# A two-block model on one core: GpSimd norms the attention's output, and the first half rows of the output projection stand one place earlier

## The edit

GpSimd does the norm's product in place of VectorE, in two pieces of 128x512, behind its last `first_inverse`; VectorE keeps the reciprocal and makes it before its first pair of turns. `attention_by_feature` waits for both pieces and stands on TensorE directly behind `to_state(0)`. ScalarE's high parts stand in front of `inverse(3, 1)`. VectorE's low parts are cut in two pairs: blocks 0 and 1 in front of the turns of the pair step (2, 2, 3, 1), blocks 2 and 3 behind `new_state(0)`. `half_row(0)` is cut into its two parts, which wait for two and for four low parts; the first stands in front of `from_state(1)`, and all later parts up to `half_row(6)` move one place ahead, so that nothing stands between `left_and_both(3, 5, 2, 5)` and `last_both(3)`.

```diff
@@ -606,6 +606,14 @@
                                   ALU.mult).then_inc(k.s["tt_first"], 1)
         pool.wait_ge(k.s["tt_first"], j + 1)
 
+    def attention_norm():
+
+        pool.wait_ge(k.s["o_fin"], 1)
+        for it in range(NCH):
+            o = k.att_o[:, it, :].rearrange("p (h q) -> p h q", h=8)
+            roots = k.small[:, 160 + 8 * it:168 + 8 * it].unsqueeze(2).to_broadcast([P, 8, 64])
+            k.nc.gpsimd.tensor_tensor(o, o, roots, ALU.mult).then_inc(k.s["o_fin"], 1)
+
     first_inverse(0)
     first_inverse(1)
     ahead = before_rwkv + 5
@@ -625,6 +633,7 @@
     pool.wait_ge(k.s["gains_made"], 3)
     first_inverse(2)
     first_inverse(3)
+    attention_norm()
     low_parts(ahead, k.total)
 
 
@@ -1247,7 +1256,7 @@
 
     def attention_by_feature():
 
-        pe.wait_ge(s["o_fin"], 1)
+        pe.wait_ge(s["o_fin"], 1 + NCH)
         pe.wait_ge(s["bc_ev"], 6)
         for b in range(AB):
             chunks = k.turn_bank[b // 2][:, (b % 2) * T:(b % 2 + 1) * T].rearrange("p (c t) -> p c t", c=NRC)
@@ -1640,7 +1649,7 @@
     def half_row(n, parts=slice(0, 2)):
 
         if n == 0:
-            pe.wait_ge(s["op_ready"], k.made["y_mix"].base + AB)
+            pe.wait_ge(s["op_ready"], k.made["y_mix"].base + 2 * parts.stop)
         elif n == 1:
             pe.wait_ge(s["tt_ev"], nth(3, 5))
         j = n // 2
@@ -1669,26 +1678,27 @@
     solve(0)
     left_and_both(3, 1, 2, 1)
     to_state(0)
+    attention_by_feature()
     left_and_both(2, 2, 3, 1)
-    attention_by_feature()
     left_and_both(3, 2, 2, 2)
+    half_row(0, slice(0, 1))
     from_state(1)
+    half_row(0, slice(1, 2))
     left_and_both(2, 3, 3, 2)
-    half_row(0)
+    half_row(2, slice(0, 1))
     solve(1)
     left_and_both(3, 3, 2, 3)
-    half_row(2, slice(0, 1))
+    half_row(2, slice(1, 2))
     to_state(1)
     left_and_both(2, 4, 3, 3)
-    half_row(2, slice(1, 2))
+    half_row(4, slice(0, 1))
     left_and_both(3, 4, 2, 4)
-    half_row(4, slice(0, 1))
+    half_row(4, slice(1, 2))
     from_state(2)
-    half_row(4, slice(1, 2))
+    half_row(6, slice(0, 1))
     left_and_both(2, 5, 3, 4)
-    half_row(6, slice(0, 1))
+    half_row(6, slice(1, 2))
     left_and_both(3, 5, 2, 5)
-    half_row(6, slice(1, 2))
     last_both(3)
     solve(2)
     state_first(2)
@@ -2557,19 +2567,16 @@
         v.wait_ge(s["o_sq"], 1)
         nv.tensor_reduce(sm[:, 128:144], squares.rearrange("p (g q) -> p g q", q=64), AX_X, ALU.add).then_inc(s["o_sq"], 1)
 
-    def attention_norm():
+    def attention_root():
 
         v.wait_ge(s["o_sqrt"], 1)
-        st.do(nv.reciprocal(sm[:, 160:176], sm[:, 144:160]))
-        st.settle()
-        o = k.att_o.rearrange("p a (h q) -> p (a h) q", h=8)
-        nv.tensor_tensor(o, o, sm[:, 160:176].unsqueeze(2).to_broadcast([P, 16, 64]), ALU.mult).then_inc(s["o_fin"], 1)
-
-    def attention_lows():
+        nv.reciprocal(sm[:, 160:176], sm[:, 144:160]).then_inc(s["o_fin"], 1)
+
+    def attention_lows(two):
 
         op = k.made["y_mix"]
-        for b in range(AB):
-            v.wait_ge(s["y_att_ev"], 2 * (b // 2) + 2)
+        v.wait_ge(s["y_att_ev"], 2 * two + 2)
+        for b in (2 * two, 2 * two + 1):
             nv.scalar_tensor_tensor(op.lo[:, b, :], k.turn_bank[b // 2][:, (b % 2) * T:(b % 2 + 1) * T],
                                     col(k, "attn_out_g_2", b), op.hi[:, b, :].bitcast(F32), ALU.mult,
                                     ALU.subtract).then_inc(s["op_ready"], 1)
@@ -2718,15 +2725,15 @@
     left_alone(2, 1)
     attention_sums()
     first_turned(3)
+    attention_root()
     for level in range(1, 5):
         between_levels(3, level, 2, level)
         if level == 1:
-            attention_norm()
-        elif level == 2:
-            attention_lows()
+            attention_lows(0)
         between_levels(2, level + 1, 3, level)
         if level == 1:
             new_state(0)
+            attention_lows(1)
         elif level == 3:
             new_state(1)
     left_alone(3, 5)
@@ -3401,8 +3408,8 @@
     attention_root()
     inverse(2, 1)
     outputs(0)
+    attention_highs()
     inverse(3, 1)
-    attention_highs()
     inverse(2, 2)
     right_side(1)
     inverse(3, 2)
```

## What the kernel has to compute

```python
z = _rmsnorm(h, mix_pre_g) @ w_in
y_att = _attention_group(z[..., :ATT_IN], cos, sin, attn_out_g)
y_rwkv = _rwkv7_group(z[..., ATT_IN:], ...)
mix = jnp.concatenate([y_att, y_rwkv], axis=-1) @ w_out
h = h + _rmsnorm(mix, mix_post_g)
```

## Baseline

| | |
|---|---|
| time, median of 3 runs | 1138.42 us (1138.2 to 1138.8) |
| the profiled execution: its own time, its span | 1138.04 us, 1136.2 us |
| instructions | 24343 |
| TensorE, weight loads | busy 1124.0 us (99%), 1047.0 us (92%) |
| VectorE, ScalarE, GpSimd | busy 542.5 us (48%), 634.2 us (56%), 916.9 us (81%) |
| granted clock of TensorE | 0.999 over the span |
| chain that ended last | PE 95%, DVE 2%, POOL 1%, ACT 1%, issue 1% |
| HBM | 167 GB/s over the span |

### Its profile

How to read it: one execution, slowest core, us unless ns; L and a number is a source line. 1 busy time by engine, 2 the same in 40 slices (tenths; PEclk the granted TensorE clock), 3 DMA queues, 4 the chain that set the end, 5 groups by cost and what they waited for, 6 DMA issues and landing times.

```text
span 1136.2 us, 24343 instructions
## 1 busy us (share of the span) xinstructions
PE 1124.0 (99%) x10090; PEld 1047.0 (92%) x10090; DVE 542.5 (48%) x1006; ACT 634.2 (56%) x1025; POOL 916.9 (81%) x709
## 2 busy tenths in 40 slices
PE   9999999999999999999999999999999999999998
PEld 9998999999998999999999999899988779999997
DVE  5542486642653223222754333477987556333333
ACT  6676675547744654454644444588765337444443
POOL 6987677875996999899699999788866046999994
PEclk9999999999999999999999999999999999999999
DMA  7656445655576666565465665565620035566552
GB/s 287 194 168 184 131 131 167 195 160 153 184 223 185 218 186 185 186 186 186 167 188 185 186 188 185 181 217 165 195 78 23 4 114 188 186 188 187 189 188 99
DMA packets 54302, 193.50 MB, mean 170 GB/s; under 512 B 6448, under 2 KB 7344, under 8 KB 53808
## 3 DMA queue, kind: packets, MB, share of 16 engines
q1 hardware_dynamic: 52464, 185.41, 52.4%
q10 hardware_dynamic: 1728, 6.53, 1.5%
HBM read 188.77 MB, written 1.05 MB: 167 GB/s over the span
## 4 chain that ended last, share of the span: by engine, by line
PE 95%; DVE 2%; POOL 1%; ACT 1%; issue 1%; DMA 0%; DVEq 0%; POOLq 0%; ACTq 0%
PE product L636 19%; PE product L638 19%; PE product L637 19%; PE bank L766 7%; PE bank L768 7%; PE bank L767 7%; PE product L1383 1%; PE product L1332 1%; PE bank L1338 1%; PE product L865 1%; PE product L794 1%; PE product L866 1%; PE product L867 1%; PE bank L823 1%; POOL weight_lo L584 1%
## 5 line engine op out<-in xcount | busy, mean ns | idle before, releaser
L584 POOL TENSOR_TENSOR weight_lo<-raw_ring,weight_hi 128x512 fp32r<-128x512 f32 x684 | 891.9, 1337 | 186.9 <-ACT weight_hi L2770 173.0
L2770 ACT ACTIVATE weight_hi<-raw_ring 128x1024 fp32r<-128x1024 f32 x338 | 356.6, 1059 | 354.4 <-DMA raw_ring<-in_ffn_gu 108.4
L636 PE MATMUL product<-operand_B_hi,weight_hi 128*128 128x256 f32 x1104 | 312.2, 283 | 0.2 <-POOL weight_lo L584 0.2
L638 PE MATMUL product<-operand_B_hi,weight_lo 128*128 128x256 f32 x1104 | 311.0, 282 | 0.0
L637 PE MATMUL product<-operand_B_lo,weight_hi 128*128 128x256 f32 x1104 | 310.6, 281 | 0.0
L636 PEld LDWEIGHTS product<-operand_B_hi,weight_hi 128*128 128x128 f32 x1104 | 207.9, 188 | 3.3 <-POOL weight_lo L584 0.4
L637 PEld LDWEIGHTS product<-operand_B_lo,weight_hi 128*128 128x128 f32 x1104 | 208.1, 188 | 3.1
L638 PEld LDWEIGHTS product<-operand_B_hi,weight_lo 128*128 128x128 f32 x1104 | 207.9, 188 | 0.0
L636 PE MATMUL product<-operand_A_hi,weight_hi 128*128 128x256 f32 x712 | 203.9, 286 | 0.1
L637 PE MATMUL product<-operand_A_lo,weight_hi 128*128 128x256 f32 x712 | 200.5, 282 | 0.0
L638 PE MATMUL product<-operand_A_hi,weight_lo 128*128 128x256 f32 x712 | 200.5, 282 | 0.0
(11 more groups left out here) (433 smaller groups left out, 1529.9 us busy)
## 6 DMA issues: line engine op xcount, KB each, us to landing
raw_ring<-in_w_in SPq DMA_DIRECT2D x95, 512.0 KB, 3.6
raw_ring<-in_ffn_gu SPq DMA_DIRECT2D x88, 512.0 KB, 3.5
raw_ring<-in_ffn_down SPq DMA_DIRECT2D x44, 512.0 KB, 3.5
raw_ring<-in_w_mlp_up SPq DMA_DIRECT2D x32, 512.0 KB, 3.5
raw_ring<-in_w_mlp_down SPq DMA_DIRECT2D x32, 512.0 KB, 3.5
raw_ring<-in_w_out SPq DMA_DIRECT2D x14, 512.0 KB, 3.7
raw_ring<-in_w_gmlp_v SPq DMA_DIRECT2D x8, 512.0 KB, 3.5
raw_ring<-in_w_branch_c SPq DMA_DIRECT2D x8, 512.0 KB, 3.6
```

The lines of the kernel that those rows point to most:

```text
L584: last = k.nc.gpsimd.tensor_tensor(k.wlo[:, slot, part], k.raw[:, slot, part], k.whi[:, slot, part].bitcast(F32), ALU.subtract)
L636: mm(ps, w_hi, op.hi[:, b, :], start=b == 0, stop=False)
L638: return mm(ps, w_lo, op.hi[:, b, :], start=False, stop=b == blocks - 1)
L2770: k.nc.scalar.activation(k.whi[:, slot, 0:w], k.raw[:, slot, 0:w], ACT.Copy).then_inc(k.s["hi_ready"], 1)
```

## A guess before measuring

TensorE was taken as the bound, busy 1124.0 of 1136.2 us, with holes in the stage read as code fetch. Terms 1.7 + 0.2 + 0.6 - 1.4 gave +1.1 us, forecast 1139.5 us, range 1137.4 to 1141.3.

## Timing with the edit

The kernel needs nearly the same time, 0.18% more.

The changed kernel took 1141.18 us in the median of 21 runs (1138.94 to 1142.31), the kernel before 1138.74 beside it (1137.84 to 1141.07): a ratio of 1.0018, 95% interval 1.0011 to 1.0024, which is +2.05 us (1.25 to 2.7). The forecast was "same", +1.1 us, 1139.5 us. The change is slower, clear of the noise, but by less than the 0.2% under which the prediction says "same"; the range, 1137.4 to 1141.3, holds the median, 0.1 us under its top.

What follows compares the result with a forecast made beforehand.

Steps and rivals of the forecast that it cites:

- The detour: TensorE waits before left_and_both(3, 2, 2, 2), as high and low parts delay VectorE's turns and ScalarE's copies: +1.7 us.
- The norm: Two GpSimd products of 1.27 us each end before to_state(0) does, margin 0.1 us, so no wait: 0.
- The split: half_row(0) on TensorE as two single parts of 0.89 us instead of one piece of 1.59: +0.2 us.
- the uncovered wait: last_both(3) waits for a copy that a half-row part had covered before: +0.6 us.
- The relief: Wide products among small ones, and the new wait letting code fetch get ahead once, shrink TensorE's holes: -1.4 us.
- "issue": Releaser shown for TensorE's holes inside steps of the stage, read as waiting for code; holes of 0.76, 1.23, 0.29 us.
- Behind the stage: After last_both(3) the order is unchanged and nothing is due by its own clock: no further change.
- A: Rival: code fetch keeps up and no hole is left in the stage: -0.7 us, 1137.7 us; chance 0.22.
- C: Rival: GpSimd needs twice 1.27 us a piece, so transposes come 2.4 us late: 1141.9 us; chance 0.05.
- B: Rival: holes only move to other products, no relief comes: +2.5 us, 1140.9 us; chance 0.20.

Runs made afterwards that it cites:

- Experiment 2: Changed kernel with VectorE's low parts 0 and 1 behind the turns of pair step (2, 2, 3, 1), not in front: ratio 1.0008 to the kernel before.
- experiment 7: Changed kernel: lows behind turns plus the fold, 0.9990; also high parts 2, 3 behind inverse(3, 1), 1.0002. Kernel before: half_row(0) cut, 0.9996; plus the fold, 0.9986.
- experiment 1: Kernel before with only the norm's two products moved to GpSimd, every other order as it was: ratio 0.9998.
- experiment 6: Changed kernel with y_norm(1)'s small product on VectorE folded into the subtraction behind it: ratio 1.0009 to the kernel before.
- experiment 5: Changed kernel with 16, 32 or 58 extra products ahead of first_left(2), moving the ends of code pages: 1139.0, 1141.13 and 1144.42 us, one run each.
- experiments 2 and 3: Experiment 2, and the changed kernel with both parts of half_row(6) back in their old places: the latter's ratio to the kernel before was 1.0018.
- experiment 4: Kernel before with 256 extra 64x64 products, four pages of code without a wait, ahead of first_left(2): 1158.55 us in a single run.
- the fold: Edit putting y_norm(1)'s mean factor 1/64 into the following subtraction, one VectorE instruction fewer: 1.0009 on the changed kernel alone.

## Looking back

### Why the prediction was right

**The detour, +1.7.** Right to a few hundredths: with the 1.10 us added, the low parts start at 881.90 (forecast 881.9), the turn at 882.69 (882.7), the copy ends at 883.60 (883.65), half_row(0) starts at 885.04 (885.0). Experiment 2 shows that VectorE's queue makes 0.7 to 0.9 us of it, experiment 7 that the last 0.7 us are the cover that went with the transposes.

**The norm, 0.** Right (experiment 1), by another size: two halves in 2.04 us, not 2.5. The prediction took the price from line 605 as "the same shape and operands in the same buffers"; but there the repeated operand runs through 64 values, here one factor stands for each 64. So the margin was 0.67 us (876.08 + 2.04 to the transposes at 878.80), not 0.1. In the run with 64 extra records, where GpSimd began later, the transposes waited 0.25 us for it.

**The split, +0.2, and the uncovered wait, +0.6.** Right: two single parts take 0.90 us each (883.94 to 884.84, 887.20 to 888.10), 0.2 more than 1.59; the wait is 0.57.

**The relief, -1.4.** This is the term that was mis-sized, and its reason failed in part. "issue" adds up to 2.3 and 2.4 us in the two profiles of the old order (before, experiment 1), to 1.4 and 2.3 in those of the changed order (after, experiment 6): a relief of 0 to 1.0, about 0.5 in the mean. What failed is the sentence that "the new wait lets the fetch get ahead once": in three of six profiles the wait held the fetch up instead (experiment 5). The lengths of steps give less: from_state(1), left_and_both(2, 3, 3, 2), left_and_both(2, 4, 3, 3), from_state(2) and left_and_both(2, 5, 3, 4), in which the holes lie, take 11.36 and 11.40 us together in the two profiles of the old order, 10.40 and 11.96 in those of the changed one, so a relief of 0.2 in the mean, from +1.0 to -0.6. With a relief of 0.2 to 0.5 the sum, 1.7 + 0.2 + 0.6 less the relief, is +2.0 to +2.3 us, measured +2.05; the whole stage, 33.85 and 35.49 us against 32.19 and 32.47, is 2.3 longer in the mean. Two profiles of each order can't say it more closely.

**Behind the stage, 0.** The prediction put this at nothing because the order there is unchanged. From last_both(3) to the end of the span the three profiles of the old order took 227.4 to 227.9 us, three of the changed one (after, experiments 2 and 3) 227.8 to 228.0: some 0.3 us more in the mean, mostly the wait in front of inner_tokens(4). So few profiles don't show that the change made it.

**The number.** The forecast of +1.1 lies under the interval of what was measured (1.25 to 2.7), and the median under the top of the range by 0.1 us: that the number held is luck in part, that the detour, the split and the uncovered wait came out is not.

**The rivals.** A is out (holes remained), C too. B, the code's holes merely moved, is what the second profile of the changed stage looks like, and what the mean is nearer to: the truth lies between the forecast and B (+2.5). The reading of "issue" as the fetch of code was an inference then; experiment 4 shows it.

**Still open:** why a packet begins 0.6 to 2 us behind the end of a page where no wait stands near it; what makes it early or late where the wait stands some 30 records behind; and what the fold saves beside the wait in front of inner_tokens(4): its gain in the traces is 0.5 to 1.2 us, the wait 0.15 to 0.83.

### What to carry to other kernels

Count the instructions of a dense stage: where small products use up 256 records in less than some 3.7 us (a page took 3.73 and 4.01 in experiment 4), TensorE stands for code, and a wide product is cover for that as well as for data; moving it moves the hole. Before work is put at the head of an engine's queue, see who waits for what is behind it, and what a moved block was hiding. And compare holes over several profiles: the same program had 0 or 0.87 us at one place.

### What the hardware showed that was not expected

A wait of 1.43 us did not buy time for the fetch of code when it stood some 6 records behind the end of a page (the packet came 1.5 us after the wait, hole 0.87 us); a wait of 1.67 us at 94 and 158 records did not hold the fetch up (no hole). A 128x8 instruction of VectorE took up to 1.30 us beside GpSimd, in ten of ten profiles to the end of a half of the split. GpSimd's 128x512 product took 1.04 us where one factor stands for 64 elements (two in 2.04), and 1.27 both with two full operands (line 584) and with an operand of 64 values repeated eight times (line 605).
